# The closing norm of a decoder step: early turns on TensorE, evictions on two engines, one row buffer for each tile

**Profile.** The page is one execution under the profiler, slowest core; times in us unless marked ns, Lnnn a source line. Parts: engine busy times, 40 slices in busy tenths (PEclk is TensorE's granted clock), DMA queues, the critical chain, the costliest instruction groups (busy, mean ns, idle before and its releaser), DMA issues.

```text
span 1499.5 us, 27977 instructions
## 1 busy us (share of the span) xinstructions
PE 1429.9 (95%) x11722; PEld 1256.9 (84%) x11722; DVE 986.6 (66%) x1713; ACT 629.4 (42%) x1031; POOL 68.8 (5%) x84
## 2 busy tenths in 40 slices
PE   5999977999999999999999998999999999999997
PEld 4887777888887777777777776899999999999997
DVE  5866998799665888888976656665434434344553
ACT  5655433645455223352223345555413324234454
POOL 0000100000000050110001000000000000000000
PEclk9999998999999999999999999999999999999999
DMA  7345434233225226333333223433333233233222
GB/s 233 106 141 148 121 117 133 84 99 94 62 88 117 74 63 168 105 88 106 93 97 83 75 59 111 132 110 118 90 94 85 85 93 92 85 86 100 88 85 85
DMA packets 282514, 153.46 MB, mean 102 GB/s; under 512 B 37428, under 2 KB 273132, under 8 KB 282381
## 3 DMA queue, kind: packets, MB, share of 16 engines
q1 hardware_dynamic: 282245, 151.15, 36.0%
q10 hardware_dynamic: 144, 0.52, 0.1%
HBM read 135.06 MB, written 17.00 MB: 101 GB/s over the span
## 4 chain that ended last, share of the span: by engine, by line
PE 76%; DVE 11%; DMA 5%; ACT 3%; issue 3%; SPq 2%; ACTq 0%; DVEq 0%
PE ps L1439 68%; DVE of L2158 3%; DVE yb L1874 1%; DVE w_lo L1791 1%; PE ps L1584 1%; DVE Xp L2073 1%; PE ps L1526 1%; PE ps L1612 1%; DVE prod L2072 1%; DMA qkv_dram<-yb 1%; DMA Lp<-lt_dram 1%; DMA w_raw<-in_w_up 1%; DMA xin<-in_x_prompt 1%; DMA zs_dram<-yb 1%; PE ps L1712 0%
## 5 line engine op out<-in xcount | busy, mean ns | idle before, releaser
L1041 ACT ACTIVATE w_hi<-w_raw 128x1024 fp32r<-128x1024 f32 (+3 forms) x258 | 232.1, 901 | 245.3 <-DMA w_raw<-in_w_down 131.5
L1791 DVE TENSOR_TENSOR w_lo<-w_raw,w_hi 128x1024 fp32r<-128x1024 f32 (+3 forms) x258 | 266.7, 1034 | 63.4 <-ACT w_hi L1041 63.0
L1439 PE MATMUL ps<-hh_hi,w_hi 128*128 128x256 f32 (+1 forms) x960 | 175.5, 324 | 3.4 <-ACT hh_hi L1131 1.9
L2158 DVE SCALAR_TENSOR_TENSOR of<-gl,wdw,of 128x512 f32<-128x512 f32 x240 | 177.5, 779 | 1.0
L1439 PE MATMUL ps<-hh_lo,w_hi 128*128 128x256 f32 (+1 forms) x960 | 178.1, 324 | 0.0
L1439 PE MATMUL ps<-hh_hi,w_lo 128*128 128x256 f32 (+1 forms) x960 | 173.8, 322 | 0.0
L1829 DVE TENSOR_TENSOR xT<-xT,ps 128x512 f32<-128x512 f32 (+2 forms) x152 | 84.0, 553 | 125.1 <-PE ps L1439 124.7
L1439 PEld LDWEIGHTS ps<-hh_hi,w_hi 128*128 128x128 f32 x960 | 143.8, 188 | 19.3 <-issue 2.7
L1439 PE MATMUL ps<-u_hi,w_hi 128*128 128x512 f32 (+2 forms) x768 | 149.9, 330 | 8.6 <-DVE xT L1829 4.7
L1439 PEld LDWEIGHTS ps<-hh_hi,w_lo 128*128 128x128 f32 x960 | 144.9, 188 | 14.0 <-issue 1.0
L1439 PEld LDWEIGHTS ps<-hh_lo,w_hi 128*128 128x128 f32 x960 | 143.7, 188 | 15.0 <-issue 2.4
(11 more groups left out here) (270 smaller groups left out, 1722.0 us busy)
## 6 DMA issues: line engine op xcount, KB each, us to landing
w_raw<-in_w_up SPq DMA_DIRECT2D x64, 512.0 KB, 4.1
w_raw<-in_w_in SPq DMA_DIRECT2D x48, 512.0 KB, 4.3
w_raw<-in_w_down SPq DMA_DIRECT2D x64, 256.0 KB, 2.8
w_raw<-in_w_down SPq DMA_DIRECT2D x32, 512.0 KB, 3.8
w_raw<-in_w_out SPq DMA_DIRECT2D x16, 512.0 KB, 3.8
w_raw<-in_w_ple_gate SPq DMA_DIRECT2D x16, 512.0 KB, 3.8
qt<-qkv_dram SPq DMA_DIRECT2D x8, 768.0 KB, 6.1
xin<-in_x_prompt SPq DMA_DIRECT2D x8, 512.0 KB, 6.6
```

The source lines that it names most:

```text
L1041: nc.scalar.activation(w_hi[job.slot][:, 0:job.kts, 0:job.m], w_raw[job.slot][:, 0:job.kts, 0:job.m], ACT.Copy).then_inc(w_hid, 1)
L1439: last = nc.tensor.matmul(dst, weights[w][:, k, 0:m], rows[:, lo:hi], start=n == 0, stop=n == size - 1)
L1791: nc.vector.tensor_tensor(w_lo[job.slot][:, 0:job.kts, 0:job.m], w_raw[job.slot][:, 0:job.kts, 0:job.m], w_hi[job.slot][:, 0:job.kts, 0:jo ...
L2158: ins = nc.vector.scalar_tensor_tensor(out=rows, in0=gl[:, p, k:k + HALF], scalar=w, in1=rows, op0=ALU.mult, op1=ALU.add)
```

**Old kernel.**

| what | value |
|---|---|
| median of three runs | 1499.19 us |
| the profiled execution, its own time | 1501.27 us |
| the profiled execution, its span | 1499.5 us |
| TensorE busy | 1429.9 us (95%) |
| VectorE busy | 986.6 us (66%) |
| ScalarE busy | 629.4 us (42%) |
| granted TensorE clock over the span | 0.989 |
| adding one square of 288 tokens to `cn` (L1890) | 0.46 us |
| span from the end of the last job's products to the end | 1481.83 to 1499.5 us |

**Task.**

```python
def rmsnorm(x, gain):
    xf = x.astype(jnp.float32)
    y = xf * lax.rsqrt(jnp.mean(xf * xf, axis=-1, keepdims=True) + EPS)
    return (y * gain.astype(jnp.float32)).astype(x.dtype)
...
    gate = jax.nn.sigmoid(rmsnorm(x, g_ple) @ w_ple_gate)
    x = x + (p_emb.astype(x.dtype) @ w_ple) * gate
...
    y_prompt = rmsnorm(yp, g_final)
    y_sample = rmsnorm(ys, g_final)
```

**Patch.** TensorE turns seven of the eight feature blocks of tiles 4, 5 and 6 right behind its last products, ahead of the sums of `cn`; the eighth block follows behind the sums. Tile 7 is turned when the logarithm has been read out of bank 6, and the sample tile when ScalarE has emptied the banks of tile 4. ScalarE multiplies tiles 4, 6 and the sample tile, VectorE tiles 5 and 7, in halves of 512 columns. Every tile has a row buffer of its own (`yall`, `ysam`). The sums of tiles 4 and 5 wait for the first piece alone. The table of the logarithm is loaded behind the last sigmoid. VectorE adds the square of a `ple` job, in both segments, behind the evictions of the next slot and not ahead of them.

```diff
-    put(end + 1, "yr", 1)
-    for n, i in enumerate(TILES[1]):
-        put(end + 2 + n, "y", i)
+    put(end, "ye")
+    put(end + 1, "yr", 1)
+    put(end + 2, "ys")
...
+        yall = at(M0, "yall", [P, HT, D], off=51200)
+        ysam = at(M0, "ysam", [NS, D], off=0)
...
+        LAST = {NT - 4: (4, 5), NT - 3: (7, 0), NT - 2: (1, 2), NT - 1: (3, 6), NT: (4, 5)}
...
+            def store_last():
+                for n, i in enumerate(TILES[1]):
+                    sp.wait_ge((ye_act, ye_dve)[n % 2], n // 2 + 1)
+                    sp.dma_start(rows_of(o["y_p"][0], o["y_s"], i), last_rows_of(i)).then_inc(st_y[PES.index(i) % 2], 16)
...
# ScalarE, take_gate
                 nc.scalar.activation(rows, rows, ACT.Sigmoid).then_inc(gt_done, 1)
+                if job.s and job.i == KT - 1 and c:
+                    table("natural_log_exp_and_others")
...
# ScalarE, last_norm
-                ac.step(nc.scalar.activation(rtok[:, cols], ltok[:, cols], ACT.Exp, scale=-0.5))
+                nc.scalar.activation(rtok[:, cols], ltok[:, cols], ACT.Exp, scale=-0.5).then_inc(yr_done, 1)
+                act.wait_ge(yr_done, s + 1)
...
+            def last_rows():
+                act.wait_ge(yr_done, 2)
+                for i in (NT - 4, NT - 2, NT):
+                    n, (a, b) = tokens_of(i)[0], LAST[i]
+                    act.wait_ge(y_tr, PES.index(i) + 1)
+                    for bank, cols in ((a, slice(0, D // 2)), (b, slice(D // 2, D))):
+                        last = nc.scalar.activation(last_rows_of(i)[0:n, cols], ps[0:n, bank, :], ACT.Copy, scale=rtok[0:n, i:i + 1])
+                    last.then_inc(ye_act, 1)
...
# TensorE, last_norm
-                pe.wait_ge(acc_n, acc_count(s, 2, KT - 1, len(PIECES[s]) - 1))
+                pe.wait_ge(acc_n, acc_count(s, 2, KT - 1, 0))
                 pe.wait_ge(b6, SIX[("yr", s)])
                 for i in TILES[s]:
                     c0, n = local(i)
+                    if s and c0 >= PIECES[s][0][1]:
+                        pe.wait_ge(acc_n, acc_count(s, 2, KT - 1, 1))
...
+            def turn(i, m):
+                c0, n = local(i)
+                return nc.tensor.transpose(ps[0:n, last_bank(i, m), m % 4 * P:(m % 4 + 1) * P], xT[1][:, m, c0:c0 + n], ident[:, :])
+
+            def early_turns():
+                gate = at_job("gate", 1, KT - 1)
+                pe.wait_ge(x_g, unit_count(1, KT - 2, 1))
...
+                for m in range(KT - 1):
+                    turn(NT - 4, m)
+                gone(pe, gate, 0)
+                gone(pe, gate, 1)
+                for m in range(KT - 1):
+                    turn(NT - 3, m)
+                gone(pe, at_job("ple", 1, KT - 1), 0)
+                for m in range(KT - 1):
+                    turn(NT - 2, m)
+
+            def late_turns():
+                pe.wait_ge(x_g, unit_count(1, KT - 1, 1))
+                for i in (NT - 4, NT - 3, NT - 2):
+                    turn(i, KT - 1).then_inc(y_tr, 1)
+                gone(pe, at_job("ple", 1, KT - 1), 1)
+                pe.wait_ge(b6, SIX[("yr", 1)] + 1)
+                for m in range(KT):
+                    last = turn(NT - 1, m)
+                last.then_inc(y_tr, 1)
+                pe.wait_ge(ye_act, 1)
+                for m in range(KT):
+                    last = turn(NT, m)
+                last.then_inc(y_tr, 1)
...
# VectorE
+            def last_rows():
+                dve.wait_ge(yr_done, 2)
+                for i in (NT - 3, NT - 1):
+                    dve.wait_ge(y_tr, PES.index(i) + 1)
+                    a, b = LAST[i]
+                    nc.vector.tensor_scalar(last_rows_of(i)[:, 0:D // 2], ps[:, a, :], rtok[:, i:i + 1], None, ALU.mult)
+                    nc.vector.tensor_scalar(last_rows_of(i)[:, D // 2:], ps[:, b, :], rtok[:, i:i + 1], None, ALU.mult).then_inc(ye_dve, 1)
...
                 for job, c in EVICT[h - 1] if h else []:
-                    if job.kind in finish:
+                    if job.kind in finish and job.kind != "ple":
                         finish[job.kind](job, c)
                 for job, c in EVICT[h]:
                     if job.kind in take:
                         take[job.kind](job, c)
+                for job, c in EVICT[h - 1] if h else []:
+                    if job.kind == "ple":
+                        finish_ple(job, c)
```

More of the change, by code:

```diff
@@ L651, in build @@
             sem(n) for n in ("sample_mm", "sample_dve", "sample_act", "sample_v_masked", "sample_decayed", "sample_ds", "sample_updated"))
+        yr_done, ye_act, ye_dve = sem("y_root"), sem("y_rows_by_act"), sem("y_rows_by_dve")
         op_hi, op_lo, h_hi, h_lo, sq_out, sq_done, acc_n = (
@@ L741, in op_rows, with last_bank, last_rows_of @@
             return op0_conv_lo[:, k - PR, :] if s == 0 and x and k >= PR else op[s][x][:, k, :]
+        LAST = {NT - 4: (4, 5), NT - 3: (7, 0), NT - 2: (1, 2), NT - 1: (3, 6), NT: (4, 5)}
+        def last_bank(i, m):
+            return LAST[i][m // 4]
+        def last_rows_of(i):
+            return yall[:, i - HT, :] if i < NT else ysam[:, :]
         def xs_of(i):
@@ L905, in store_y @@
                 sp.dma_start(rows_of(o["y_p"][0], o["y_s"], i), yrow[e % 2][0:tokens_of(i)[0], :]).then_inc(st_y[e % 2], 16)
-            stages = {"spq": spill_qkv, "spz": spill_z, "qt": load_qt, "zt": load_zt, "pr": store_pairs, "bl": store_rates, "lp": load_pairs,
+            def store_last():
+                for n, i in enumerate(TILES[1]):
+                    sp.wait_ge((ye_act, ye_dve)[n % 2], n // 2 + 1)
+                    sp.dma_start(rows_of(o["y_p"][0], o["y_s"], i), last_rows_of(i)).then_inc(st_y[PES.index(i) % 2], 16)
+            stages = {"ys": store_last, "spq": spill_qkv, "spz": spill_z, "qt": load_qt, "zt": load_zt, "pr": store_pairs, "bl": store_rates, "lp": load_pairs,
                       "tt": store_inverses, "tl": load_inverses, "xr": load_rows, "s0": load_states, "ss": store_state,
@@ L1359, in y_rows @@
                                      ACT.Copy, scale=rtok[0:n, i:i + 1]).then_inc(y_cp, 1)
-            stages = {"xq": lambda: row_sums(TILES[1]), "x": rows_hi, "gs": softplus, "ge": gate_exps, "si": silu, "tok": squares,
+            def last_rows():
[6 more added lines that the diff above has]
+                    last.then_inc(ye_act, 1)
+            stages = {"ys": last_rows, "xq": lambda: row_sums(TILES[1]), "x": rows_hi, "gs": softplus, "ge": gate_exps, "si": silu, "tok": squares,
                       "dk": decays, "nr": norms, "bk": back, "bl": turned_rates, "uw": inverse_times, "gsq": gate_square, "gno": gate_rms,
@@ L1761, in y_rows @@
                 last.then_inc(y_tr, 1)
-            stages = {"vec": vectors, "his": histories, "x": rows_in, "abt": logits, "ge": gate_sums, "dk": decays, "tok": tokens,
+            def turn(i, m):
[4 more added lines that the diff above has]
+                pe.wait_ge(x_g, unit_count(1, KT - 2, 1))
+                pe.wait_ge(y_cp, HT)
+                pe.wait_ge(b6, SIX[("st", 1, 1)] + 2)
+                for m in range(KT - 1):
[20 more added lines that the diff above has]
+                last.then_inc(y_tr, 1)
+            stages = {"ye": early_turns, "ys": late_turns, "vec": vectors, "his": histories, "x": rows_in, "abt": logits, "ge": gate_sums, "dk": decays, "tok": tokens,
                       "bk": back, "bl": turned_rates, "pr": pairs, "uw": inverse_times, "c1": chunk_state, "c2": chunk_values, "got": transpose_out,
@@ L2206, in p_rows @@
                                         pp[s][0][:, :, c0:c0 + n].bitcast(F32), ALU.subtract).then_inc(b6, 1)
-            stages = {"vec": vectors, "his": histories, "xs": scale_rows, "x": rows_lo, "abt": logits, "ga": softplus_in, "gm": gate_rows,
+            def last_rows():
[5 more added lines that the diff above has]
+                    nc.vector.tensor_scalar(last_rows_of(i)[:, D // 2:], ps[:, b, :], rtok[:, i:i + 1], None, ALU.mult).then_inc(ye_dve, 1)
+            stages = {"ys": last_rows, "vec": vectors, "his": histories, "xs": scale_rows, "x": rows_lo, "abt": logits, "ga": softplus_in, "gm": gate_rows,
                       "ns": norm_sums, "sc": scaled, "pr": decayed, "inv0": inverse_start, "inv": inverse_columns, "c1": new_values,
```

**Estimate beforehand.** TensorE was taken to bound the kernel up to the last product, 1481.83 us. First store 1487.4 + 0.6 + 5.4 + 0.9 = 1494.3, 5.2 us under 1499.5; from 1499.19 that gives 1494.0 us, range 1492.8 to 1495.8.

**Effect.** The edit hardly moved the run time (-0.38%).

The changed kernel takes 1493.24 us, the median of five runs (1491.53 to 1494.13), against 1499.17 us before (five runs, 1496.41 to 1499.4). The ratio is 0.9962 with a 95% interval of 0.995 to 0.9973, which is 4.0 to 7.5 us of 1499.17.

What follows compares the result with a forecast made beforehand.

Steps and rivals of the forecast that it cites:

- the first store: Behind the last product: first store issued at about 1487.4 us, 2.0 us earlier than before.
- A buffer for each tile closes the gaps: At the stores: two row buffers made later pairs wait for landings, leaving DMA gaps of about 0.8 and 0.8 us.
- Early turns take work off the chain: Behind the last product: 21 turns take 2.8 us and fit between 1481.83 and about 1484.6, where TensorE idled.
- The last square comes 0.5 us earlier: On VectorE: second piece no longer waits behind first piece's square; with the table load off the path, about 0.5 us.
- the table load leave the path: Before the last square: the load goes off the path; with VectorE's new order this gives about 0.5 us together.
- Sums and root: Behind the last square: sums of cn cost nearer 1.0 than 1.45 us; root done near 1486.1 instead of 1486.95.
- Two engines evict at once: Behind the root: two engines evict turned tiles, about 1.2 us a tile, against a single 1.11 or so before.
- The bandwidth sets the end: From the first store: 0.6 us to first data, 5.4 us for 2.23 MB at 410 GB/s, 0.9 us behind.
- The loss feared in the 16 pairs of gate and ple: Rival: one displaced 0.46 us VectorE square holds up TensorE per pair, losing 7.4 us, time 1501.4; chance of slower 0.02.

**Why the prediction was right on the end, and which of its steps missed.**

The main cause of the gain is that the last five tiles leave in one unbroken stream, which starts earlier. From the end of the last product to the end of the kernel it is 12.74 us in place of 17.67. Of these 4.93 us, 2.26 lie ahead of the first store (5.30 in place of 7.56 us behind the last product) and 2.67 behind it (7.44 in place of 10.11 us). The prediction gave 5.2 us, as 2.0 and 3.2, and a time of 1494.0 us; measured were 1493.24 us. The 2.26 us ahead of the first store are 0.50 for an earlier last square, 0.70 for sums that end sooner behind it and 1.22 for the first eviction, which no longer waits for turns, less 0.16 since the first eviction and the issue behind it take longer (1.30 us in place of 1.14).

- **A buffer for each tile closes the gaps: shown, and the largest part.** With the change kept but two row buffers, the evictions waited for landings again, the stores came in bursts, and the distance was 15.65 us: 2.91 us of the 4.93 were gone.
- **Buffers bring less when the rows are not ready.** Own buffers added to the old kernel, and nothing else, gave 16.00 us, a gain of 1.67 us: no eviction waited for a landing, but three waited 2.4 us in all for the turns, which took 0.20 us each at a granted clock of 0.50. How much of this is the waiting and how much the clock stays open: in that execution the clock stayed low longer than in the old kernel's trace (0.50 against 0.77 between 1488 and 1490 us), and ten executions leave 1.3 to 4.6 us for the gain.
- **Early turns take work off the chain: shown.** With tiles 4 to 6 turned behind the sums the distance was 14.18 us, 1.44 us more than after the change: 0.91 us of it in a later first store and 0.53 in a sag of the stream.
- **The last square comes 0.5 us earlier: right, 2.44 us behind the last product in place of 2.94, but the reason was half wrong.** The prediction let the table load leave the path. It was not on it: before, the load ended at 1486.00 us and the sums at 1486.27. The earlier load holds ScalarE while the first piece's square is due, and only the order on VectorE hides that: with the old order and the early load the last square came at 3.48 us and the distance was 13.84 us. The order is thus worth 1.10 us beside the early load, and the 0.5 us are what the two leave together; the early load alone was not run.
- **Sums and root: a little better than forecast.** The sums took 1.11 us where about 1.0 was forecast, but four of the ten need the first piece alone and ran ahead of the last square. The root ended 3.92 us behind the last product; forecast was 4.3. What the sums' early start brings by itself was not run.
- **Two engines evict at once: the time per tile was near the forecast 1.2 us (ScalarE 1.2, VectorE 1.4), and it brought nothing.** With ScalarE alone the distance was 12.73 us. Four tiles took it 4.73 us, 1.18 us each, while a 512 KB store takes 1.28 us at 410 GB/s, so one engine feeds the stream.
- **The bandwidth sets the end: right, but two of its terms were sized 0.5 us too small together.** From first issue to the end the forecast was 0.6 us to the first data, 5.4 for the data and 0.9 behind them, 6.9 us in all; it was 7.44. The first data came about 0.8 us behind the issue. They did so before too, at about 1490.2 us with the issue at 1489.39, so the 0.6 us were read too short from the old trace. The data took about 5.7 us: the last two slices of 0.4 us ran at 318 and 277 GB/s, not at 410.
- **The loss feared in the 16 pairs of gate and ple did not come.** The weight splits of the second segment's pairs are 7.50 us apart before and after, and across the first segment's pairs the distance between the two traces stays as it was: 2.29 us at the 124th split (763.75 and 761.46 us), 2.20 us at the 247th (1435.75 and 1433.55 us).

The parts taken out one at a time cost 2.91, 1.44, 1.10 and 0 us, 5.45 together, more than the 4.93 that all bring: they are not independent.

The first store came 0.3 us earlier than forecast and the stores took 0.5 us longer, so the errors cancel in part and leave 0.3 us; that the sum came so near is partly luck. The medians lie 5.93 us apart and the trace accounts for 4.93 of them. The measured ratio (0.9962, 0.995 to 0.9973) holds these 4.93 us, but it cannot confirm them to better than 2 us.

The Trainium skill, DMA: Bandwidth & Descriptors, section Specifications, puts the ceiling of the SBUF side at 435 GB/s and the share of a core at its HBM at about 358. The trace after the change shows 389 to 420 GB/s for stores from this one core, 405 on average in its twelve full slices, under the first and over the second figure; the measurement decides.

**What to carry to other kernels.**

At the end of a kernel, work back from the stores: bytes divided by the rate that the trace shows is a floor, and what can be gained is the gaps between the stores and the time to the first of them. Buffers are what closes the gaps, but only if the engines behind them produce a tile faster than its store takes (here 1.28 us); where one engine already did, a second one brought nothing here. Work that needs no result of a long wait goes into the wait, and a table load moved early has to be looked at for what it now stands in front of.

**What was not expected.**

**The early turns also hold TensorE's clock.** The windows of the kernel before and of the kernel after (us; busy time of PE, PEld, DVE, ACT and POOL; then the granted clock, DMA share and GB/s):

```profile
1482.00:1485.00 3.00, 0.18 (x2) 0.18 (x2) 1.74 (x5) 1.96 (x5) 0.00 (x0) 1.00 0.00 0
1485.00:1488.00 3.00, 3.00 (x19) 2.97 (x20) 0.00 (x0) 1.61 (x4) 0.00 (x0) 0.59 0.00 0
```

```profile
1479.50:1482.00 2.50, 2.50 (x26) 2.50 (x24) 1.97 (x5) 2.42 (x5) 0.00 (x0) 1.00 0.00 0
1482.00:1484.00 2.00, 1.90 (x17) 1.66 (x17) 0.48 (x1) 1.04 (x4) 0.00 (x0) 1.00 0.00 0
```

Before, TensorE was idle from 1481.83 to 1484.82 us, and the granted clock fell to 0.59 of full speed in the next stretch; in the old kernel with own row buffers it reached 0.50, which is the lower of the two levels, 1.2 of 2.4 GHz. After the change TensorE works through and stays at 1.00. In the changed kernel with the early turns moved behind the sums, and an idle time of only 1.73 us, the clock was 0.50 in the stretch of the turns too. So part of what the early turns bring, and part of why buffers alone brought 1.67 us, is the clock: a turn took 0.20 us at 0.50 and 0.12 us at 1.00. How much of the gain this makes was not run apart. The Trainium skill, TensorE: Matmul & The Clock Gate, section Part 1: The HAM clock gate, says that the default state is throttled and that activity releases it; these traces agree, with 0.50 behind the idle time and 1.00 without it.

**Executions differ early on.** The start of the same weight split, the 35th, lay between 260.78 and 265.15 us in the traces of the seven kernels, ahead of everything that differs between the kernels. In the three with the latest start (265.15, 264.34 and 263.71 us) the granted clock between 180 and 250 us was 0.93, in the other four 0.95; what sets either was not tried.
